# Output projections started before their last inputs, inverse transforms by parts, one-hot rows for the first expert pair, and 25 unused products

### What does this kernel compute?

```python
# first block, and the same frame for both layers of the second
x = x + g1 * (concatenate([ya, yb, yc], -1) @ w_out)   # yc: the scan's output, normed and gated
h2 = rms(x) * norm2_w * (1 + sc2) + sh2
g_logits, e_logits = h2 @ w_grp + b_grp, h2 @ w_exp + b_exp
# the best group, in it the best two experts, gates from both
y = sum of gate * (silu(h2 @ w1[e]) * (h2 @ w3[e])) @ w2[e]   # over the two experts of each token
x = x + g2 * y

# Hyena mixer: u = h @ w_in + b_in, a convolution of 3 taps, then
z = v
for o, gate in enumerate((x1, x2)):
    z = gate * (irfft(rfft(z, 2 * L) * k_f[o], 2 * L)[:L] + z * bias[o])
x = x + g1 * (z @ w_out)
```

### What was edited?

1. Output projections. Blocks 0 to 5 of the contraction are summed before the last inputs are there (in the first block between and behind the scan's products; in the attention layer behind the jobs 13 and 14 of the head loop and around the last value product), and blocks 6 and 7 follow. The four banks are kept for this time. In the Hyena layer each tile is summed by halves, as the halves of the inverse transform are drained.
2. Inverse transforms. The four banks of a half are taken together, and each of the four parts of the product with the filter is used as soon as it is there. VectorE makes all four parts; GpSimd made the fourth before. Both halves of the rows are turned before the spectra.
3. The rows of the first pair come from 16 products of the normed rows with the one-hot matrix of places, in place of the gather and the transposes.
4. 20 products of the identity with itself are put ahead of the ranks and 5 behind them, into a bank that nobody reads.
5. The router's weights are scaled earlier, its shift is added earlier, and VectorE and ScalarE read the flag of the branch behind the experts at the third pair and not behind the last.

```diff
@@ -561,9 +561,14 @@
                 bank_of[tile] = banks[i]
                 return banks[i]
 
-            def take(*tile):
+            def take(*tile, keep=False):
+                while turn[0] % 7 in kept:
+                    turn[0] += 1
+                i = turn[0] % 7
                 turn[0] += 1
-                return hold((turn[0] - 1) % 7, *tile)
+                if keep:
+                    kept.add(i)
+                return hold(i, *tile)
 
             def products(out_ap, pairs, start=True, stop=True, loose=False):
                 for n, (l, r) in enumerate(pairs):
...
@@ -612,15 +617,27 @@
                                      ).then_inc(*done(T, *keys))
                     after_slot()
 
-            def routed_rows(tag, layer, cols, after_slot):
+            def shift_row_of(layer):
+                n = ROUTER[layer][1].shape[1]
+                b = take("shift_row", layer)
+                t.wait_ge(*at("route_scaled", layer))
+                products(b[:, 0:n], [(ones[:, :], shift_sum[layer])]).then_inc(*done(T, ("filled", "shift_row", layer)))
+
+            def mixed(tag, cols, c0, i, k_from, k_to):
+                ws = weights(tag, c0)[:, 0:KD * BANK].rearrange("p (k n) -> p k n", k=KD)
+                if k_from == 0:
+                    take(tag, c0, i, keep=True)
+                b = bank_of[tag, c0, i]
+                made = products(b[:, :], [(cols[:, k, i * P:(i + 1) * P], ws[:, k, :]) for k in range(k_from, k_to)],
+                                start=k_from == 0, stop=k_to == KD)
+                if k_to == KD:
+                    if (c0, i) == (BANK, TT - 1):
+                        kept.clear()
+                    made.then_inc(*done(T, ("filled", tag, c0, i), *([("spent", tag, c0)] if i == TT - 1 else [])))
+
+            def routed_rows(tag, layer, product):
                 route_w, route_b = ROUTER[layer]
                 n, logits = route_b.shape[1], {}
-
-                def product(c0, i):
-                    ws = weights(tag, c0)[:, 0:KD * BANK].rearrange("p (k n) -> p k n", k=KD)
-                    b = take(tag, c0, i)
-                    keys = [("filled", tag, c0, i)] + ([("spent", tag, c0)] if i == TT - 1 else [])
-                    products(b[:, :], [(cols[:, k, i * P:(i + 1) * P], ws[:, k, :]) for k in range(KD)]).then_inc(*done(T, *keys))
 
                 def turn_x(c0, i):
                     b = take("x_cols", layer, c0, i)
...
@@ -728,6 +740,13 @@
                 chosen, hot, table, picked, scatter = m["chosen"], m["hot"], m["table"], m["picked"], m["scatter"]
                 step = lambda: next(behind, None)
 
+                def stay_busy(count):
+                    hold(7, "unused", layer)
+                    for _ in range(count):
+                        nc.tensor.matmul(banks[7][:, 0:P], ident[:, :], ident[:, :], start=True, stop=True, skip_group_check=True)
+                    holder[7] = None
+
+                stay_busy(20)
                 b = take("ranks", layer)
                 t.wait_ge(*at("chosen", layer))
                 for i in range(TT):
...
@@ -762,9 +781,17 @@
                             products(b[:, :], [(scatter[:, i, :], m["y_rows"][pr % 3][:, hs])]
                                      ).then_inc(*done(T, ("filled", "back", layer, half, i)))
 
+                stay_busy(5)
                 t.wait_ge(*at("hot", layer, 0))
                 of_slots("slots", 0, 0, 2)
-                turn_rows(0)
+                for i in range(TT):
+                    t.wait_ge(*at("normed", AFFINE[layer], i))
+                for k0 in (0, 4):
+                    b = take("picked", layer, 0, k0)
+                    for k in range(4):
+                        made = products(b[:, k * P:(k + 1) * P], [(h_rows[:, i, (k0 + k) * P:(k0 + k + 1) * P],
+                                                                   hot[0][:, i, 0:2, :].rearrange("p e s -> p (e s)")) for i in range(TT)])
+                    made.then_inc(*done(T, ("filled", "picked", layer, 0, k0)))
                 for pr in range(pairs):
                     q, j, e0, off = pr // 2, pr % 2, 2 * pr, pr % 2 * 2
                     cols = [picked[j][:, :, c * PLACES:(c + 1) * PLACES] for c in range(2)]
...
@@ -1058,6 +1085,10 @@
                             made = products(b[:, c * P:(c + 1) * P], [(g, g)])
                         made.then_inc(*done(T, ("filled", "level", d, j, par)))
                     next(behind, None)
+            shift_row_of("one")
+            t.wait_ge(*at("drained", "values", 7))
+            t.wait_ge(*at("drained", "ya"))
+            early = lambda c0, i: mixed("w_out", mix_cols, c0, i, 0, 6)
             for i in range(TT):
                 for par in range(2):
                     b = take("scanned", i, par)
...
@@ -1073,12 +1104,13 @@
                                                   scan_state[d][state_at[d, i][0] % 2][halves64[par], pair, :]) for d in range(2)],
                                         start=False)
                     made.then_inc(*done(T, ("filled", "scanned", i, par)))
+                early(0, i)
+            for i in range(TT):
+                early(BANK, i)
             t.wait_ge(*at("o_gated", 1))
             rows_to_cols("yc", lambda i, k: o_rows[:, i, k * P:(k + 1) * P], 2)
             t.wait_ge(*at("drained", "yc", 0))
-            t.wait_ge(*at("drained", "values", 7))
-            t.wait_ge(*at("drained", "ya"))
-            routed_rows("w_out", "one", mix_cols, lambda: next(behind, None))
+            routed_rows("w_out", "one", lambda c0, i: mixed("w_out", mix_cols, c0, i, 6, KD))
             for _ in behind:
                 pass
             t.wait_ge(*at("places"))
...
@@ -1139,10 +1173,19 @@
                 made.then_inc(*done(T, ("filled", "probs2_t", n)))
                 if i == 0 and h:
                     values2(h - 1)
-                step()
+                if n % 4 != 3:
+                    step()
+                if n in early:
+                    t.wait_ge(*at("drained", "values2", 5))
+                    mixed("mla_o", h_cols, *early[n], 0, 6)
+            for _ in behind:
+                pass
+            mixed("mla_o", h_cols, BANK, 0, 0, 6)
             values2(7)
+            mixed("mla_o", h_cols, BANK, 1, 0, 6)
+            t.wait_ge(*at("drained", "values2", 6))
             t.wait_ge(*at("drained", "values2", 7))
-            routed_rows("mla_o", "two0", h_cols, step)
+            routed_rows("mla_o", "two0", lambda c0, i: mixed("mla_o", h_cols, c0, i, 6, KD))
             experts("two0", iter(()))
             rest("two0")
 
...
@@ -1161,37 +1204,47 @@
             fc = weights("fourier")
             ahead = fc[:, 0:1024].rearrange("p (k f) -> p k f", k=TT)
             back = fc[:, 1024:2048].rearrange("p (k t) -> p k t", k=4)
-            t.wait_ge(*at("convolved", 23))
+            shift_row_of("two1")
             for o in range(2):
                 for hv in range(2):
                     if o:
                         t.wait_ge(*at("drained", "back_time", 0, hv, 3))
+                    else:
+                        t.wait_ge(*at("convolved", 19 + 4 * hv))
                     for i in range(TT):
                         b = take("z_rows", o, hv, i)
                         for k in range(4):
                             made = transpose(b[:, k * P:(k + 1) * P], gated_from(o, hv * 4 + k)[:, i * P:(i + 1) * P])
                         made.then_inc(*done(T, ("filled", "z_rows", o, hv, i)))
+                for hv in range(2):
                     for f4 in range(4):
                         b = take("spectrum", o, hv, f4)
                         t.wait_ge(*at("drained", "z_rows", o, hv, 1))
                         products(b[:, :], [(ahead[:, i, f4 * P:(f4 + 1) * P], h_rows[:, i, hv * BANK:(hv + 1) * BANK]) for i in range(TT)]
                                  ).then_inc(*done(T, ("filled", "spectrum", o, hv, f4)))
                 for hv in range(2):
-                    for dt in range(4):
-                        b = take("back_time", o, hv, dt)
-                        for part in (2, 3):
-                            t.wait_ge(*at("product", o, hv, part))
-                        keys = [("spent", "fourier")] if (o, hv, dt) == (1, 1, 3) else []
-                        products(b[:, 0:TOKENS], [(prod[hv][f4][:, dt * P:(dt + 1) * P], back[:, f4, :]) for f4 in range(4)]
-                                 ).then_inc(*done(T, ("filled", "back_time", o, hv, dt), *keys))
-            t.wait_ge(*at("drained", "back_time", 1, 1, 3))
-            routed_rows("hy_out", "two1", u[:, 8:16, :], lambda: None)
+                    outs = [take("back_time", o, hv, dt) for dt in range(4)]
+                    for f4 in range(4):
+                        t.wait_ge(*at("product", o, hv, f4))
+                        for dt in range(4):
+                            made = products(outs[dt][:, 0:TOKENS], [(prod[hv][f4][:, dt * P:(dt + 1) * P], back[:, f4, :])],
```

(72 more changed lines are left out.)

### What does the profiler show before the change?

One profiled execution on the slowest core, in us unless ns is written; L12 is line 12 of the kernel. 1 busy time (PEld: TensorE's weight loads), 2 busy tenths in 40 slices (PEclk: granted clock), 3 DMA queues, 4 the chain that ended last, 5 costly groups with the idle time before them and its releaser, 6 DMA issues.

```text
span 1528.5 us, 14794 instructions
## 1 busy us (share of the span) xinstructions
PE 1303.0 (85%) x6000; PEld 650.4 (43%) x6000; DVE 565.0 (37%) x1239; ACT 275.5 (18%) x581; POOL 179.7 (12%) x208
## 2 busy tenths in 40 slices
PE   4999799885799989899898957886998799896986
PEld 2454236643234434333343333344333686553432
DVE  1364535423233332342243235333223433643323
ACT  2202622112010011111010033222111212202110
POOL 0000100003001101011010113101111001211112
PEclk9999899886989999999999978898999999997999
DMA  9935894815979999999999694984797910582995
GB/s 367 411 149 202 314 400 154 319 67 191 411 329 402 428 425 425 429 421 425 407 422 429 251 353 193 372 330 162 313 429 315 379 36 1 198 358 109 397 428 223
DMA packets 49019, 472.83 MB, mean 309 GB/s; under 512 B 11899, under 2 KB 12174, under 8 KB 21704
## 3 DMA queue, kind: packets, MB, share of 16 engines
q1 hardware_dynamic: 33080, 430.79, 68.7%
q0 software_dynamic: 14656, 37.02, 6.9%
q10 hardware_dynamic: 1200, 3.90, 0.7%
HBM read 467.99 MB, written 29.96 MB: 326 GB/s over the span
## 4 chain that ended last, share of the span: by engine, by line
PE 66%; DMA 16%; DVE 10%; ACT 3%; issue 3%; POOL 1%; SPq 0%; DVEq 0%; POOLq 0%; ACTq 0%
PE bank L570 26%; PE bank L779 18%; DMA weights<-in_up_one 8%; PE bank L815 8%; PE bank L949 5%; PE bank L575 4%; DMA work<-h_two,slot_ids 3%; PE bank L669 3%; DMA weights<-in_mod_one_cols 2%; PE bank L958 2%; ACT work L2047 1%; POOL x L2399 1%; DMA spare<-in_ada_b 1%; DVE small L1209 1%; DMA h_one<-h_rows 1%
## 5 line engine op out<-in xcount | busy, mean ns | idle before, releaser
L779 PE MATMUL bank<-weights,work 128*64 128x512 f32 x1408 | 342.8, 614 | 16.3 <-DMA weights<-in_up_one 13.9
L779 PEld LDWEIGHTS bank<-weights,work 128*64 128x64 f32 x1408 | 114.2, 141 | 223.5 <-issue 197.5
L815 PE MATMUL bank<-weights,work 128*64 128x512 f32 x704 | 161.6, 609 | 12.7 <-ACT work L2146 12.4
L575 PE MATMUL bank<-ident,work 128*128 128x128 f32 x582 | 93.5, 299 | 66.2 <-DVE work L1202 24.0
L570 PE MATMUL bank<-work 64*128 64x128 f32 (+9 forms) x808 | 115.2, 304 | 11.8 <-DVE work L1810 4.3
L575 PEld LDWEIGHTS bank<-ident,work 128*128 128x128 f32 x582 | 69.4, 152 | 112.9 <-DVE work L1202 33.6
L815 PEld LDWEIGHTS bank<-weights,work 128*64 128x64 f32 x704 | 54.0, 140 | 104.8 <-issue 104.8
L570 PEld LDWEIGHTS bank<-work 128*64 128x64 f32 (+2 forms) x808 | 68.8, 168 | 60.6 <-issue 31.2
L1518 DVE TENSOR_TENSOR work<-bank,work 128x512 f32<-128x512 f32 x16 | 11.1, 692 | 223.2 <-PE bank L779 223.2
L1206 DVE SCALAR_TENSOR_TENSOR work<-bank,work,gates_row 128x512 f32<-128x512 f32 x64 | 48.0, 750 | 120.6 <-PE bank L815 120.5
L2135 ACT ACTIVATE work<-bank 128x512 f32<-128x512 f32 (+1 forms) x32 | 15.7, 491 | 400.5 <-PE bank L779 400.5
(11 more groups left out here) (307 smaller groups left out, 1392.7 us busy)
## 6 DMA issues: line engine op xcount, KB each, us to landing
weights<-in_gate_one SPq DMA_DIRECT2D x32, 2048.0 KB, 17.1
weights<-in_up_one SPq DMA_DIRECT2D x32, 2048.0 KB, 18.8
weights<-in_down_one SPq DMA_DIRECT2D x32, 2048.0 KB, 15.6
weights<-in_mod_two_cols SPq DMA_DIRECT2D x24, 2048.0 KB, 11.8
weights<-in_both_two SPq DMA_DIRECT2D x24, 2048.0 KB, 17.6
weights<-in_mod_one_cols SPq DMA_DIRECT2D x12, 2048.0 KB, 18.1
weights<-in_down_two SPq DMA_DIRECT2D x12, 2048.0 KB, 17.4
weights<-in_hy_in_cols SPq DMA_DIRECT2D x6, 2048.0 KB, 21.6
```

The source lines that it names most:

```text
L575: return nc.tensor.transpose(out_ap, in_ap, ident[0:in_ap.shape[0], 0:in_ap.shape[0]])
L779: made = nc.tensor.matmul(b[halves64[c], 0:width], cols[c][:, k, :], ws[:, k, :], start=k == 0, stop=k == KD - 1, skip_group_check=True)
L815: made = nc.tensor.matmul(b[halves64[c], :], m["act_cols"][j][:, ft, halves64[c]], wd[c][:, ft, hs], start=ft == 0, stop=ft == n_ft - 1, s ...
```

### How fast was the old version?

| | before |
|---|---|
| median of 3 runs | 1539.6 us (1533.68 to 1544.02) |
| profiled execution, its own time | 1530.27 us |
| span of its profile | 1528.5 us |
| TensorE (PE) busy | 1303.0 us, 85% |
| VectorE (DVE) busy | 565.0 us, 37% |
| ScalarE (ACT) busy | 275.5 us, 18% |
| GpSimd (POOL) busy | 179.7 us, 12% |
| HBM traffic | 326 GB/s over the span |

### What was predicted before the run?

TensorE was taken to bound most of the kernel (1303.0 us busy of 1528.5), with the change acting mainly where it waits. Savings summed to 32.5 us, little discounted: 1509 us predicted from 1539.6, range 1494 to 1525.

### Faster or slower?

Change in run time: -3.1%.

| | before | after |
|---|---|---|
| median | 1536.64 us (4 runs, 1527.65 to 1544.02) | 1487.99 us (4 runs, 1482.23 to 1494.19) |
| ratio | | 0.9687, 95% interval 0.9619 to 0.9754 |
| profiled execution, its own time | 1530.27 us | 1487.25 us |
| span | 1528.5 us | 1485.4 us |
| TensorE busy, mean clock | 1303.0 us, 0.932 | 1315.9 us, 0.952 |

The kernel is 43.1 us shorter in the two spans, and 48.7 us in the medians.

What follows compares the result with a forecast made beforehand.

Steps and rivals of the forecast that it cites:

- that for the choice of experts: From expert choice to first expert products: first block 5 and 1.5 us, attention block 4 us, Fourier block 5 us saved.
- that for the attention layer: Attention head loop: TensorE already about four fifths busy, so early projection parts fill only its last gaps, 2 us saved.
- The term for the transforms: Fourier (Hyena) block: VectorE's multiplications alone take 8.2 us per half against 9.1; 6 us saved for both inverse transforms.
- The first block's projection: First block, scan products to output projection: three quarters need no wait and the clock stays up, 9 us saved.
- part by part: Inverse transforms: the transform follows VectorE's multiplications by parts, though the second half's four banks wait for the first half's gating.
- an earlier start carries through the first block's weight stream: First block's expert stage: weight stream is the limit, but TensorE releases its slots, so an earlier start carries to its end.
- The strongest way to the other side: Clock falls despite unused products, which take twice their time, delaying ranks 5 us per layer; weight stream swallows gain; 1545 us.

### Why was the prediction right in direction and too cautious in size?

The forecast summed 32.5 us of savings and took 1509 us, at best 1494; the kernel took 1488.0 us. The direction and most of the mechanisms were right. Two terms of the sum failed: that for the choice of experts was too small (15.5 us for 24.7), and that for the attention layer left out one part of the change altogether (2 us for 9.4). The term for the transforms was too large.

**What made the kernel faster.** Of the 43.1 us between the two spans, 24.7 lie between the last logits products and the second pair of experts, in three layers. With gather and transposes for the first pair put back and the unused products left out, these stretches took 1.6 us longer than before the change, and the kernel 1516.8 us in place of 1488.0. So the main cause is that the first pair's rows come from 16 one-hot products at full clock, with no indirect DMA in the chain. One-hot rows without unused products took 1500.5 us; unused products with the gather took 1514.4 us. By the stretches the first gains 18.4 us, the second 1.3 us, and both together 26.3 us over neither.

**The term for the choice was too small: 15.5 us forecast, 24.7 measured.** The forecast took 5 us for the rows and 1.5 us for the clock in the first block, 4 us and 5 us in the two layers. It priced the gather by its 4.3 to 5.8 us and the one-hot products by 4 us. But behind the gather also stood the transposes at half clock (1.13 us in the chain) and the copy's 1.5 us, which now runs beside the products. In the first block the store of the rows (8.12 us), which the forecast named without a price, ended last: the gather began 11.8 us behind the last logits products, against 9.7 and 9.3 us in the two other layers. And the clock was counted only for the expert products, while ranks (1.48 to 0.84 us in the Hyena layer), slot numbers and rows run faster as well: the Hyena layer's choice shows a clock of 1.00 after, and 0.55 before. The choice gained 8.1, 4.9 and 5.4 us and the first pairs 1.5, 1.7 and 3.1 us.

The Trainium skill ("TensorE: Matmul & The Clock Gate", section "What's actually happening") says that "the default state is throttled, and activity releases the throttle". The runs agree: after 4.66 us without a product TensorE began at half clock, and with the unused products in that gap it stayed at 1.00 in this layer. They also show the limit of the means: followed by a wait of 5.4 to 5.6 us for the gather, the same 25 products left the next expert stage at 10.0 us (attention) and 9.1 us (Hyena) where full clock gives 7.0.

**The attention layer was misjudged: 2 us forecast, 9.4 measured.** The forecast read TensorE's load from the last 17 us of the head loop and looked for gaps there alone. For these it was about right: with the projection put back behind the loop four waits came back there, 2.6 us together. What it put at nothing is the other part: the change also skips every fourth step of the modulation that runs behind the head loop's jobs. Before, such a step made VectorE wait 3.67 us for a bias load, TensorE stood for 2.75 us and came back at half clock (a modulation step of 3.64 us in place of 1.92). With the steps spread TensorE has other work at that time. With a step behind every job put back the wait was 2.62 us and the half clock was back, 4.4 us more than in the changed kernel; in the six profiles with spread steps the wait is 0.92 to 2.36 us and the clock stays up. The whole 9.4 us are in part luck: in four further runs with this layer's code unchanged the stretch took 92.3 to 95.6 us, and not 90.7, because the clock came back later behind the wait ahead of the heads or the wait for the bias load was longer.

**The first block's projection was right: 9 us forecast, 7.3 measured** (7.3 to 8.9 over the runs that left it alone). The wait for VectorE's norm is filled with early parts and the clock of the stretch rose from 0.76 to 0.84. This was not tried alone.

**The transforms were too large: 6 us forecast, 3.3 measured** for the whole Hyena stretch; with the old ones put back it took 107.5 us, and 105.0 to 106.5 with the new, so 1.0 to 2.5 us are theirs. The contention was read rightly: VectorE's multiplications fell from up to 1.76 us to 0.69, and its run of parts from 18.1 to 16.5 us for each transform. What failed is that TensorE follows "part by part": the second half's banks wait for the first half's gating, as the forecast itself said, and VectorE comes to this gating only behind all eight parts, so TensorE still stands until then. Its second half then started at half clock (1.2 GHz) and took 8.83 us in place of 7.14, which gives back 1.7 us; in the second transform the last 64 matmuls took 22.43 us, and 20.88 with the old transforms, 1.6 us more. The Trainium skill ("SBUF — State Buffer", section "Who interferes with whom") calls the port pair that VectorE and GpSimd share an exclusive lock. The times agree that the two hold each other up; whether it is a lock they can't tell.

**That an earlier start carries through the first block's weight stream was right.** The first expert product came 16.5 us earlier, the end of this expert stage 18.9 us earlier, though the chain there runs through waits for weights of over 20 us. The queue that loads the weights waits for TensorE to free its slots (349.6 us in all behind the gate and up products), which fits a stream that moved as a whole. Of the gain in the attention layer, 2.3 us were given back in its own expert stage. With the gather put back this stage took 109.7 and 110.0 us, as long as before, so the loss goes with the one-hot rows; the gathers of 10 us that stand in its chain are the same as before, and part of the loss is a down product of 5.14 us in place of 3.65 behind one of them.

**The strongest way to the other side didn't come.** It was that the unused products take twice their time and delay the ranks by 5 us in each layer. The 20 unused products took 4.7 us in both layers of the second block, where the choice needs 4.5 to 4.7 us, and 6.3 us in the first block, where it needs 5.2: they delayed the ranks by about 1 us there and not elsewhere.

### What carries over to other kernels?

A wait on TensorE can cost twice: its own length, and half speed for what follows. So price a removed wait by both, and count all the small products behind it. Unused products paid here only where real work followed them at once: in front of one-hot rows they gave 7.9 us, in front of another wait 1.3, which is too little to tell from nothing. And look for the waits along the whole stretch, above all where an in-order engine runs work of two streams: a load late for the one holds up the other. Before a gain of a few microseconds is put down to an edit, look how much the same stretch varies where the code is the same.

### What did the runs show of the hardware?

- The clock recovers within the work that follows a gap, at a point that varies: the same 32 one-hot products, each time behind about 4.5 to 5.2 us without a product and the ranks, took 5.47, 5.17 and 6.58 us in three layers of one run, and 3.84 us at full clock.
- Unused products don't always hold the clock: their first 40 instructions took 4.71 us in three stretches and 6.34 us in the other three of the two runs (the changed kernel, and that with the gather back) that were read for it.
- Moving a fourth of the multiplications from GpSimd to VectorE made VectorE's own busy time shorter: 50.4 us in the Hyena stretch with the old transforms put back, 46.4 us with the new ones, while GpSimd's fell from 20.9 to 1.7 us.
- With the same code the attention stretch took 90.7 to 95.6 us in five profiles. Behind its first wait of about 7 us, the 24 transpose instructions and the 12 of the products after them took 4.49 and 3.82 us in the fastest and 5.31 and 5.16 us in the slowest.
